# A recurrent-head solver on Trainium2: the inverse's second orientation made by transposes instead of a second update product

### What does this kernel compute?

```python
diff = gc[..., :, None] - gc[..., None, :]
decay = jnp.where(tril, jnp.exp(jnp.where(tril, diff, 0.0)), 0.0)
lower = jnp.where(strict, jnp.einsum('bhnik,bhnjk->bhnij', k_beta, kc) * decay, 0.0)
t_inv = lax.linalg.triangular_solve(eye + lower, jnp.broadcast_to(eye, lower.shape),
                                    left_side=True, lower=True, unit_diagonal=True)
u = t_inv @ v_beta
w = t_inv @ (k_beta * jnp.exp(gc)[..., None])
```

### What does the change do?

Level 0 of the inverse is now made by VectorE alone (mask, then plus identity); GpSimd no longer makes `solve_S` for level 0. The first product that put the inverse into bank 3, and the five updates of bank 3, are gone. In their place, from level 2 on, ScalarE copies bank 2 to `solve_kept` once VectorE has taken X, TensorE transposes that copy into bank 3 behind the S·X product, and VectorE masks Y out of bank 3. In level 1, Y is masked in place. The next head's projection is spread anew: 9 pieces before the first transpose of the inverse in place of 14, one right behind it, then two per level (one in the sixth) in place of one, and 3 in place of 4 behind the levels. ScalarE's copies of raw projections and its rounding of weights follow.

```diff
@@ GpSimd
                 pool.wait_ge(sem("l_ready"), h + 1)
-                level(0)
+                level(1)
+                level(2)
                 in_turn(pool, "k_tok_ready", h)
                 in_turn(pool, "v_tok_ready", h)
-                pool.wait_ge(sem("eye_ready"), h + 1)
-                level(1)
-                level(2)
@@ ScalarE
                 for lv in range(1, 7):
+                    if lv > 1:
+                        act.wait_ge(sem("TT_done"), h * 7 + lv)
+                        act.wait_ge(sem("X_ready"), h * 6 + lv)
+                        copy(flat_rows(solve_kept[:]), bank[2][:]).then_inc(sem("solve_copied"), 1)
                     act.wait_ge(sem("n_done"), h * 6 + lv)
-                    copy(flat_rows(solve_N[:]), bank[4][:]).then_inc(sem("N_ready"), 1)
-                    if lv == 2:
+                    copy(flat_rows(solve_N[:]), bank[4][:]).then_inc(sem("solve_copied"), 1)
+                    if lv == 4:
...
-                    if split and lv in (3, 4):
-                        next_high(lv - 3)
-                    if lv == 5:
+                    if split and lv in (3, 5):
+                        next_high(lv // 2 - 1)
+                    if lv == 6:
@@ TensorE
-                fill(0, 0, KD)
+                fill(0, 0, 6)
...
-                fill(1, 0, 2)
+                fill(0, 6, 7)
...
-                fill(1, 2, 6)
+                fill(0, 7, KD)
+                fill(1, 0, 1)
...
-                for t in range(TT):
-                    last = mm(bank[3][:, tiles[t]], ident[:], solve_Y[:, t, :], start=t == 0, stop=True, skip_group_check=True)
-                last.then_inc(sem("T_done"), 1)
+                fill(1, 1, 2)
                 for lv in range(1, 7):
-                    pe.wait_ge(sem("S_ready"), h * 7 + lv + 1)
+                    pe.wait_ge(sem("S_ready"), h * 6 + lv)
                     pe.wait_ge(sem("X_ready"), h * 6 + lv)
...
-                    if lv < 3:
-                        fill(1, 5 + lv, 6 + lv)
+                    if lv > 1:
+                        pe.wait_ge(sem("solve_copied"), h * 11 + 2 * lv - 2)
+                        for t in range(TT):
+                            last = pe.transpose(bank[3][:, tiles[t]], solve_kept[:, t, :], ident[:])
+                        last.then_inc(sem("T_done"), 1)
+                    if lv < 4:
+                        fill(1, 2 * lv, 2 * lv + 1)
                     else:
-                        fill(2, lv - 3, lv - 2)
-                    pe.wait_ge(sem("N_ready"), h * 6 + lv)
+                        fill(2, 2 * lv - 8, 2 * lv - 7)
+                    pe.wait_ge(sem("solve_copied"), h * 11 + 2 * lv - 1)
...
-                    if lv < 6:
-                        for t in range(TT):
-                            last = mm(bank[3][:, tiles[t]], solve_N[:, t, :], solve_Y[:, t, :], start=False, stop=True, skip_group_check=True)
-                        last.then_inc(sem("T_done"), 1)
-                fill(2, 4, 6)
+                    if lv < 4:
+                        fill(1, 2 * lv + 1, 2 * lv + 2)
+                    elif lv < 6:
+                        fill(2, 2 * lv - 7, 2 * lv - 6)
+                fill(2, 5, 6)
@@ VectorE
                 tt(flat_rows(l_neg[:]), flat_rows(l_neg[:]), bank[3][:], ALU.mult).then_inc(sem("l_ready"), 1)
+                dve.drain()
+                tt(solve_Y[:], l_neg[:], level_mask[:, 0:1, :].to_broadcast([P, TT, P]), ALU.mult)
+                dve.drain()
+                tt(solve_Y[:], solve_Y[:], ident[:].unsqueeze(1).to_broadcast([P, TT, P]), ALU.add).then_inc(sem("eye_ready"), 1)
                 decayed_queries(1)
-                dve.wait_ge(sem("S_ready"), h * 7 + 1)
-                tt(solve_Y[:], solve_S[:, 0], ident[:].unsqueeze(1).to_broadcast([P, TT, P]), ALU.add).then_inc(sem("eye_ready"), 1)
+                dve.drain()
...
-                    dve.wait_ge(sem("T_done"), h * 6 + lv)
-                    tt(solve_Y[:], bank[3][:].rearrange("p (t n) -> p t n", t=TT), mask, ALU.mult).then_inc(sem("Y_ready"), 1)
+                    if lv > 1:
+                        dve.wait_ge(sem("T_done"), h * 5 + lv - 1)
+                    whole = bank[3][:].rearrange("p (t n) -> p t n", t=TT) if lv > 1 else solve_Y[:]
+                    tt(solve_Y[:], whole, mask, ALU.mult).then_inc(sem("Y_ready"), 1)
```

More of the change, by code:

```diff
@@ L152, in build @@
         q_sq = at("q_sq", r.pos - 4096, [P, SEQ])
+        solve_kept = at("solve_kept", r.pos - 2048, [P, TT, P])
         z_silu = r("z_silu", [P, SEQ])
```

### What did one profiled run look like?

One profiled execution on the slowest core, in us unless ns is written; L12 is line 12 of the kernel. 1 busy time (PEld: TensorE's weight loads), 2 busy tenths in 40 slices (PEclk: granted clock), 3 DMA queues, 4 the chain that ended last, 5 costly groups with the idle time before them and its releaser, 6 DMA issues.

```text
span 2674.5 us, 35342 instructions
## 1 busy us (share of the span) xinstructions
PE 2602.1 (97%) x14344; PEld 1984.2 (74%) x14344; DVE 1045.8 (39%) x1896; ACT 853.7 (32%) x1483; POOL 807.1 (30%) x643
## 2 busy tenths in 40 slices
PE   7999999999999999999998899999999999999998
PEld 3888888885568885444543897988888987988887
DVE  4776777624322152221222796300011785200012
ACT  4554444324332241000001437322223246322222
POOL 2223433200124320000000442344455433344453
PEclk9999999999999999999999999999999999999999
DMA  7132111311114248999999221222222321232221
GB/s 245 42 99 87 63 63 39 110 68 40 52 37 133 88 171 371 426 427 426 426 426 406 95 80 33 94 95 95 95 95 81 104 69 50 86 102 95 95 95 48
DMA packets 189624, 384.53 MB, mean 144 GB/s; under 512 B 11953, under 2 KB 146997, under 8 KB 163893
## 3 DMA queue, kind: packets, MB, share of 16 engines
q1 hardware_dynamic: 188288, 381.69, 38.3%
q10 hardware_dynamic: 1205, 0.99, 0.1%
HBM read 380.55 MB, written 2.10 MB: 143 GB/s over the span
## 4 chain that ended last, share of the span: by engine, by line
PE 85%; DVE 5%; ACT 3%; DMA 2%; DVEq 2%; issue 1%; SPq 1%; ACTq 0%; POOL 0%
PE bank L1783 14%; PE bank L1787 14%; PE bank L1788 14%; PE bank L2073 11%; PE bank L2020 2%; PE bank L1647 1%; PE bank L1638 1%; PE bank L1539 1%; PE bank L1537 1%; PE bank L1538 1%; PE bank L1837 1%; DVE conf L3091 1%; DMA place<-in_w_up 1%; PE bank L1554 1%; PE bank L1854 1%
## 5 line engine op out<-in xcount | busy, mean ns | idle before, releaser
L768 POOL TENSOR_TENSOR w_lo<-ring,w_hi 128x512 fp32r<-128x512 f32 x384 | 522.6, 1392 | 666.9 <-ACT w_hi L818 666.9
L818 ACT ACTIVATE w_hi<-ring 128x2048 fp32r<-128x2048 f32 x96 | 184.0, 1917 | 619.5 <-PE bank L1783 619.5
L1783 PE MATMUL bank<-hT_hi,w_hi 128*128 128x512 f32 (+1 forms) x944 | 356.6, 378 | 8.6 <-DVE hT_lo L3021 6.2
L1788 PE MATMUL bank<-hT_hi,w_lo 128*128 128x512 f32 (+1 forms) x944 | 351.6, 372 | 0.0
L1787 PE MATMUL bank<-hT_lo,w_hi 128*128 128x512 f32 (+1 forms) x944 | 351.4, 372 | 0.0
L1783 PEld LDWEIGHTS bank<-hT_hi,w_hi 128*128 128x128 f32 x944 | 179.0, 190 | 40.4 <-issue 6.1
L1788 PEld LDWEIGHTS bank<-hT_hi,w_lo 128*128 128x128 f32 x944 | 178.7, 189 | 30.7
L1787 PEld LDWEIGHTS bank<-hT_lo,w_hi 128*128 128x128 f32 x944 | 179.1, 190 | 30.1 <-issue 1.0
L3232 DVE TENSOR_TENSOR ffn_hT<-ffn_sg,bank 128x512 f32<-128x512 f32 x44 | 30.2, 687 | 414.8 <-PE bank L1788 414.8
L739 POOL TENSOR_TENSOR solve_S<-l_neg,level_mask 128x512 f32<-128x512 f32 x56 | 80.6, 1445 | 355.8 <-DVE l_neg L2616 331.5
L768 POOL TENSOR_TENSOR w_lo_m<-ring,w_hi_m 128x512 fp32r<-128x512 f32 x64 | 82.4, 1320 | 305.3 <-ACT w_hi_m L818 305.3
(11 more groups left out here) (556 smaller groups left out, 5379.8 us busy)
## 6 DMA issues: line engine op xcount, KB each, us to landing
ring<-in_w_gate SPq DMA_DIRECT2D x56, 1024.0 KB, 8.7
ring<-in_w_down SPq DMA_DIRECT2D x52, 1024.0 KB, 6.9
ring<-in_w_up SPq DMA_DIRECT2D x46, 1024.0 KB, 8.3
place<-in_w_up SPq DMA_DIRECT2D x40, 1024.0 KB, 18.4
place<-in_w_down SPq DMA_DIRECT2D x34, 1024.0 KB, 24.6
ring<-in_w_in SPq DMA_DIRECT2D x33, 1024.0 KB, 5.2
place<-in_w_gate SPq DMA_DIRECT2D x30, 1024.0 KB, 24.3
head_w<-in_w_in SPq DMA_DIRECT2D x32, 512.0 KB, 7.5
```

The lines of the kernel that those rows point to most:

```text
L768: last = pool.tensor_tensor(w_lo[m % 2][:, cs], src[:, cs], w_hi[m % 2][:, cs].bitcast(F32), ALU.subtract)
L818: return act.activation(dst, src, ACT.Copy)
L1783: first = mm(dst, a[0], b[0], start=start, stop=False)
L1788: return mm(dst, a[1], b[0], start=False, stop=stop)
```

### What were the times without the change?

| | value |
|---|---|
| time, median of 3 runs | 2675.16 us (2674.35 to 2675.78) |
| profiled execution: time, span | 2676.34 us, 2674.5 us |
| TensorE busy, whole span | 2602.1 us (97%) |
| VectorE, ScalarE, GpSimd busy | 1045.8, 853.7, 807.1 us |
| solver loop over the heads | about 84 to 540 us of the span |
| stretch 264 to 324 us: TensorE, VectorE, ScalarE, GpSimd busy | 59.24, 43.40, 28.27, 20.49 us of 60.00 |
| granted TensorE clock in that stretch | 1.00 |

### Faster or slower?

Run time went up by 1.3%.

| | before | changed |
|---|---|---|
| time, median of 4 runs | 2675.47 us (2674.35 to 2676.46) | 2708.07 us (2707.92 to 2710.25) |
| ratio to before, 95% interval | | 1.013 [1.0118, 1.0143] |
| profiled span | 2674.5 us | 2708.3 us |
| TensorE busy | 2602.1 us | 2585.9 us |

The kernel became 32.6 us slower, although TensorE is busy 16 us less. The first fence is one level of the changed kernel's timeline (start, us, engine, line, operation, idle before and releaser), the counterpart of the earlier trace rows.

The account below looks back on a forecast made before the run. It took TensorE as the bound before (59.24 of 60 us busy), then VectorE's longer chain: 4 to 6 us more in levels, 2.5 to 3.5 less ahead, likeliest 1.9 per head, 15 over eight, giving 2690 us (2668 to 2706).

Parts of the forecast that it names:

- a gain ahead of the levels: Ahead of the levels: five pieces fewer and level 0 made earlier bring the first X forward by 2.5 to 3.5 us.
- The main cause: Levels: Y waits for S·X and transposes, convolution still before next X; 4 to 6 us more, X of level 2 to 6.
- TensorE's saving: TensorE, per head: about 3.3 us less work, 27 us over eight heads, not expected to show because Y moves.
- 5.7 less 2.2: TensorE work per head: six bank 3 products removed (5.7 us), less five groups of transposes added (2.2); given as about 3.3.
- VectorE's chain: One level: X, S·X, transposes, hand-overs, Y and convolution in sequence, 4.65 us against 3.79 before.
- 4 less 3.5: Low end of the sum per head: levels' loss less gain ahead of them, given as 0 us longer.
- 5.7 was said: Levels 2 and 3: near 5.7 us, where GpSimd doubles a convolution step to 1.59 us or the intra products follow.
- the end of the solver: Behind the levels: stays as it is, no change in time.

### Why was the prediction right or wrong?

The prediction was 2690 us, within 2668 to 2706, slower with 0.63. The time was 2708.07 us against 2675.47, a ratio of 1.013 [1.0118, 1.0143]. The direction was right, for the reason given; the size was too small by half, since one term of the sum, a gain ahead of the levels, did not come.

- **The main cause, called rightly.** X and Y are the two masked operands that each level of the inverse needs. Y is now made behind the S·X product and the transposes, and VectorE's convolution step still stands between Y and the next X. In a head the stretch from X of level 2 to X of level 6 went from 15.57 to 20.09 us, 4.5 us more; the prediction said 4 to 6. Over the first seven heads that is 31.7 us, and 3.0 more in the last, a little over the whole 32.6 us measured. Two runs show it. With the convolution step moved between X and Y, except in levels 1 and 4, this stretch fell to 18.30 us and the kernel to 2694.06 us. With only the transposes changed, and all else as before, the stretch was 21.03 us at the least and the kernel took 2743.33 us; its one piece of projection per level in place of two did not shorten a level (4.65 us for 4.70 at level 5).
- **How the 4.5 us divide.** Moving the step from behind Y gave 1.8 us back (20.09 less 18.30). It stayed behind Y in level 4, which took 4.99 us where the other levels took 4.43 to 4.44. The rest is the longer way to Y: a level without a convolution behind Y takes 4.43 us where level 5 took 3.79 before.
- **TensorE's saving.** The prediction did not expect it to show, and that was right. Its size, 3.3 us of work per head, was high: at a granted clock of 1.00 TensorE was busy 58.74 of 59.50 us in a head before and 56.66 of 64.10 us after, 2.1 us less. Before, TensorE's work and the chain through VectorE took nearly the same time in a level, so that a full TensorE did not mean that it alone was the limit.
- **The step that failed: "five pieces fewer and the earlier level 0 bring the first X forward by 2.5 to 3.5 us".** Measured: 0.23 us in a head (13.84 to 13.61). The five pieces did their part: the product that level 0 is cut from started 1.8 us earlier in the head (7.49 us for 9.30). But from there to the end of level 0 it took 4.28 us on VectorE, and had taken 3.16 us by way of GpSimd. VectorE's two operations ran beside GpSimd's first two and took 1.83 and 1.59 us in place of 0.69 each, and TensorE stood idle 2.08 us. The operation of the decayed queries, which stands between level 0 and X on VectorE, then took 1.75 us in place of 0.69. With GpSimd held back until level 0 was made, all three took 0.69 us, and the first X came at 10.99 us. The prediction had the price of such an overlap in its own rows, 1.59 us for a convolution step, and used it only for the levels. With 0.23 us in place of this term, its own sum would give 30 to 46 us over eight heads (an estimate), and 32.6 lies in that.
- **The deeper fault of that step.** It took the phase ahead of the levels and the levels as independent terms. In the kernel with GpSimd held back the first X came 2.9 us earlier than before the change, as forecast. But the kernel took 2707.87 us, no less: GpSimd's work then lay beside the convolution steps, and levels 1 and 2 were 1.0 us longer each. With level 0 back on GpSimd the first X came at 11.90 us, and the kernel took 2713.4 us. So what was missing from the sum could not have been had by curing the collision alone.
- **Clock, not in the sum.** The second and third head of the changed kernel ran at a granted clock of 1.00 and cost 64.03 less 59.55, so 4.5 us more each without any loss of clock. The four heads behind them took 0.2 to 1.6 us more than that, 2.5 us together, all of it in level 1 and in low-clock stretches; the first took 67.32 us where it took 60.71, in part from one such stretch. In the kernel before, no two heads from the second to the seventh differed by more than 0.02 us. The part of the clock in the 32.6 us is therefore a few us; no run separates it.
- **The three parts of the change.** The spread of the pieces alone: 2677.76 us, about 4 more than before. The transposes alone: 69 more. With the spread added to the transposes: 2713.4 us, so there the same spread saves 30. With level 0 on VectorE besides: 2708.07 us, 5 less, with intervals that overlap (1.0132 to 1.0166 and 1.0118 to 1.0143 of the kernel before). The spread is worth little where TensorE is full, and much where it would idle, both by the earlier first X (11.90 us for 13.85) and by fewer falls of the clock in the levels.
- **Slips of the sum.** 5.7 less 2.2 is 3.5 us and not 3.3; the terms of VectorE's chain add up to 4.60 us and not 4.65; 4 less 3.5 is 0.5 us and not 0. None changes the outcome. The chain itself was near: level 5 took 4.70 us, levels 2 and 3 took 5.34 and 5.07 where 5.7 was said, and the end of the solver, said to stay, grew from 4.96 to 5.19 us.

### What carries over to other kernels?

Before work is taken from a busy engine, add up the dependency chain beside it. Where chain and work took nearly the same time, as here, 2.1 us less work per head gave nothing, and the operand that came later cost 4.5 us. On an engine that works in order, independent work belongs in the wait of the chain and not behind its last link, unless its own input comes late: in the one level where the moved convolution needed a fresh copy from ScalarE, TensorE idled 2.71 us for it. Two engines that slow each other are one resource for a sum: here moving one operation between them either way, or holding one back, changed the kernel by 0.2% at most.

### What did the runs show of the hardware?

- VectorE operations with both inputs in SBUF took longer beside GpSimd, and those that read a PSUM bank did not: in the changed kernel the level-0 mask and addition took 1.83 and 1.59 us beside GpSimd and 0.69 each without it, while the mask of X stayed at 0.68 to 0.69 us in every place, beside GpSimd too. The Trainium skill, page "SBUF — State Buffer", section "SBUF: two separate sides", says that VectorE operations with two SBUF inputs and GpSimd operations that read SBUF take turns at a common pair of ports, held for a whole instruction. The trace agrees with it in these numbers. The first operation of the convolution, a tensor_scalar with one large SBUF input, was slowed too: 1.26 us beside GpSimd in the changed kernel and 0.49 without it. Not expected was how evenly the two queues alternate once both have several such operations ready: two convolution steps beside GpSimd took 3.23 us for 1.58, so each about 0.8 us more.
- TensorE's granted clock fell to the lower of its two levels (1.2 for 2.4 GHz) in a loop where TensorE was still busy nine tenths of the time: it fell in five of the seven heads ahead of the last, and in one of these, at 57.96 us busy of 64.21, the clock was 0.97 on the mean. In the changed kernel a fall came behind a stretch with 1.60 us of work in 3.68, yet two heads with the same stretch (1.67 in 3.74) stayed at 1.00. With the transposes alone it came behind levels with 3.38 us of work in 6.36, and heads of that one program differ by up to 5 us (66.0 to 70.9). At the lower level a product of eight matmuls took 2.05 us for 1.13, and a 512-column matmul started every 0.43 us for 0.23.
- A group of four 128x128 fp32 transposes cost TensorE 0.36 us from start to start ahead of a projection piece, as in the levels, and 0.44 ahead of other matmuls, so about half of a group of four fp32 products of that size (0.89).
